# RWKV quarters: k's first tile of the next quarter in steps through joins and sums, k's second in its old place, and e with a shared stationary block

## The chip, the cores and the metric

One core of one Trainium2 chip runs the whole program. The metric is the device time of one execution in microseconds (us). Three runs of the kernel before took 1518.77, 1523.55 and 1524.56; the median is 1523.55.

## The reference

Two transformer blocks over x of [1, 512, 1024]. The second block's first half is what the change touches: h = rms_norm(x); z = h @ w_in; then RWKV-7 time mixing over 16 heads of 64 channels:

```python
prev = jnp.pad(z, ((0, 0), (1, 0), (0, 0)))[:, :-1]
z = z + (prev - z) * mu
r, k, v, wd, ad, gd = split_cols(z, RWKV_SPLIT)          # 1024, 1024, 1024, 64, 64, 160
decay = jnp.exp(-jnp.exp(w_log))                         # from wd
a = jax.nn.sigmoid(a0 + ad @ a2)
kk = heads(k * k_k); kk = kk / jnp.maximum(jnp.sqrt(jnp.sum(kk * kk, -1, keepdims=True)), 1e-12)
k = k * (1.0 + (a - 1.0) * k_a)
# scan over 512 tokens, per head, state 64x64:
sa = einsum('bhvk,bhk->bhv', state, -kk_t)
state = state * w_t + sa[..., None] * (kk * a)_t + v_t[..., None] * k_t
y_t = einsum('bhvk,bhk->bhv', state, r_t)
```

Behind it stand a group norm of y, a bonus term and a gate; then sparse attention (whose first projections are "kcvc"), the merge, and a feed-forward part. The first block comes before all this.

## The kernel before, in words

All arithmetic is fp32. A projection is computed as three fp32r matmuls for each of eight slices of 128 channels: high part by high, high by low, low by high (`mm3`). A weight piece of 1024 rows by 128 columns is loaded by SyncE into a ring of three slots, ScalarE copies its high part (`stream_more`, to `weights_hi`), VectorE subtracts to get the low part (`weights_lo`), and TensorE takes the pieces in order (`take_piece`). A job j is one use of a PSUM bank: TensorE claims it (`claim`, waits until the bank's previous use is read), fills it, and one engine reads it and gives it back. Jobs are numbered in an order written out by hand, and bank use goes round the eight banks in that order.

The RWKV part runs in four quarters q = 0 to 3 of four heads each. Every engine has its own program, in order. On TensorE a quarter is: the short products decay and a (four); k's second tile (`J[q, "k", 1]`, 24 matmuls of 512 columns); r's first tile; "ss", thin sums of k's squares by head (`by_head`), which need ScalarE's squares of both mixed k tiles; r's second tile; v's tiles with short products in between; the gram products; the inverse of a triangular 64x64 block for each chunk of 64 tokens, by doubling (`pair_of_tiles`, jobs "pa" and "pd", the last being "pd" 3); then the **joins** of blocks (`join`, jobs "mu" and "my", levels 0 and 1, two halves g), with the transposes "ta", the products "x0", the gates and the transposes "out" of the quarter before; then w, e, s; then the first k tile of the next quarter (`j_next`; behind quarter 3 the first "kcvc" tile) in eight steps of one slice (`some_channels`) between the **state chain's** seven steps, each of which waits for VectorE's state of the step before; y's products lie between too. w multiplies by blocks of x_a; e multiplies each stationary block `w_a[.., DH:P]` by `br` and by `b_tok`, in separate products; s and y sum over chunks.

ScalarE's program at the turn of a quarter: copy y's first half, mix k's first tile (`mix_of`: it reads the bank), copy y's second half, split r's first piece, square y, then the sigmoids of decay and a, the square of k's first tile, the mix of k's second, the split of r's second piece, the square of k's second. VectorE: mixes, sums, the running sum of decay (`tensor_tensor_scan`), the low parts. Ahead of e VectorE makes the low parts of both pieces of the next k (`stream_to(next_k)`). GpSimd does the masks of the blocks and the gate of the output.

Nearly all matmuls carry line 861 (the helper `mm`) and transposes line 874, so rows are told apart by form and time. In the trace each fp32 product has two load records and two matmul records; an fp32r one has one of each. In the trace quarter 2's joins run from 549 to 561, its e from 564 to 567, its state chain to 583, and quarter 3 starts there.

Of the kernel before, what the change touches and what calls it, by code (L numbers as in the profile page):

```python
# [102 lines left out]
def build_program(nc, d, x_saved, fc_saved, out):  # L103

    with ExitStack() as ctx:
# [138 lines left out]
        v_tok, b_tok, k_tok = (view(at + 1024 * n, TT, 256) for n in range(3))  # L244
        at += 3072
        bonus, last_p, kk_stat = (view(at + 16 * n, 16) for n in range(3))
        at += 48
        gram, ba = view(at, TT, 4, 192), view(at + 3072, TT, 4, DH)
        pw_even, invt, e_late, inv = (view(at + 4096 + 1024 * n, TT, 4, DH) for n in range(4))
# [167 lines left out]
        for q in range(4):  # L417
# [3 lines left out]
            job(q, "k", 1)  # L421
# [19 lines left out]
            for g in range(2):  # L441
                job(q, "pd", g, 3)
            def joins(kind, lev, g):
                for n in range(2):
                    job(q, kind, g, n, lev)
# [22 lines left out]
            if q < 3:  # L468
                job(q + 1, "k", 0)
# [40 lines left out]

        full = [sem(f"bank_full{b}") for b in range(BANKS)]
        free = [sem(f"bank_free{b}") for b in range(BANKS)]

        def bank_use(j):
# [3 lines left out]
            b, n = (j - first_of_all_banks) % BANKS, (j - first_of_all_banks) // BANKS  # L518
            return b, n + ((first_of_all_banks - b + FEW_BANKS - 1) // FEW_BANKS if b < FEW_BANKS else 0)
# [338 lines left out]
        def _(pe):  # L858
# [370 lines left out]
            for q in range(4):  # L1229
# [6 lines left out]
                to_channels(J[q, "k", 1], h_both)  # L1236
# [71 lines left out]
                for g in range(2):  # L1308
                    wait_read(pe, J[q, "pa", g, 2])
                    wait_read(pe, J[q, "pd", g, 2])  # L1310
                    pair_of_tiles(J[q, "pd", g, 3], g, pw_odd, invt)
                for g in range(2):
# [3 lines left out]
                for n in range(2):  # L1316
                    transposes(J[q, "ta", n], [a_r[:, n, c, 0, :] for c in range(TT)])
                pe.wait_ge(sem("inv_turned"), 4 * q + 1)
                joined(q, "mu", 0, 0)
                join(q, "my", 0, 0, inv, mid)  # L1320
                pe.wait_ge(sem("v_centred"), q + 1)
                for n in range(2):
                    claim(pe, J[q, "x0", n])
                for c in range(TT):
                    for x in range(2):
                        wait_read(pe, J[q, "gram", c, x])
                    for x in range(2):
                        for n in range(2):
# [3 lines left out]
                            if c == TT - 1 and x == 1:  # L1332
                                fill(j, ins)
                pe.wait_ge(sem("inv_turned"), 4 * q + 2)
                joined(q, "mu", 0, 1)
                join(q, "my", 0, 1, inv, mid)
                for g in range(2):
# [8 lines left out]
                if q:  # L1346
                    rwkv_out(q - 1)

# [16 lines left out]
                gates_of(q, 2)  # L1365
                for kind in ("tb", "tk"):
                    for n in range(2):
                        wait_read(pe, J[q, kind, n])
                for g in range(2):
# [4 lines left out]
                    for c in (2 * g, 2 * g + 1):  # L1374
                        for m in range(2):
                            for n in range(2):
                                at_ = 256 * m + P * n + DH * (c % 2)
                                for z in range(2):
                                    j = J[q, "e", g, z]
# [1681 lines left out]
```

## Time and profile before

| | |
|---|---|
| median of three runs | 1523.55 us |
| profiled execution, whole time | 1519.72 us |
| its span | 1517.9 us |
| mean granted TensorE clock | 0.993 |
| TensorE matmul busy | 1476.1 us, 97% |
| VectorE busy | 911.2 us, 60% |
| ScalarE busy | 695.3 us, 46% |
| GpSimd busy | 119.0 us, 8% |

A row of the timeline has a start, a busy time, the engine and line, the operation, output and inputs by name, sizes, a count, and in brackets the idle time before it with what ended it. PE is TensorE's matmuls, PEld its weight loads, DVE VectorE, ACT ScalarE, POOL GpSimd, SPq SyncE's queue. "issue" is time for which the profile shows no wait. A row of the chain has a start, a length and the engine that held it.

### The profile page before, as it was taken

What the parts mean: (1) busy time and instruction counts of PE and PEld (TensorE: products, weight loads), DVE (VectorE), ACT (ScalarE), POOL (GpSimd) and SP (SyncE); (2) the same over time, 40 slices, a digit from 0 to 9 for tenths busy, and PEclk for the clock granted to TensorE, in tenths of its full rate; (3) what the DMA queues carried; (4) which work ended last, traced back from release to release, by engine and by line L of the source; (5) the groups of instructions that cost most, each with busy time, mean ns of one, the idle gap of its engine ahead of it and who ended that gap; (6) DMA issues with size and microseconds to landing.
All of it is one profiled execution on the core that took longest, in us unless ns stands there. A gap on an engine that the chain in (4) does not pass through costs nothing.

```text
span 1517.9 us, 31464 instructions
## 1 busy us (share of the span) xinstructions
PE 1476.1 (97%) x13362; PEld 1203.7 (79%) x13362; DVE 911.2 (60%) x1725; ACT 695.3 (46%) x1283; POOL 119.0 (8%) x78
## 2 busy tenths in 40 slices
PE   6999999999999999999999999999999999999998
PEld 5877868778688787878787777888887888888886
DVE  4658475558576685852358996442455777777223
ACT  5563275464352645333338997322253333334132
POOL 0004000002224042330000000000000000000000
PEclk9999999999999999999999999999999999999999
DMA  6232205331110111116220001323341323232231
GB/s 220 85 112 84 84 29 182 114 111 38 30 58 10 56 39 48 40 30 156 83 84 29 2 2 43 111 83 111 139 139 43 111 84 111 84 111 83 98 111 70
DMA packets 110970, 123.68 MB, mean 81 GB/s; under 512 B 22344, under 2 KB 94664, under 8 KB 110448
## 3 DMA queue, kind: packets, MB, share of 16 engines
q1 hardware_dynamic: 107904, 114.26, 24.0%
q10 hardware_dynamic: 2928, 7.41, 1.4%
q8 instruction: 107, 1.75, 0.5%
q14 instruction: 31, 0.25, 0.1%
HBM read 117.45 MB, written 4.21 MB: 80 GB/s over the span
## 4 chain that ended last, share of the span: by engine, by line
PE 85%; ACT 5%; DVE 5%; issue 2%; DMA 1%; SPq 1%; POOLq 0%; POOL 0%; DVEq 0%; ACTq 0%
PE bank L861 81%; PE bank L874 4%; ACT arena L1584 3%; DVE arena L2223 1%; ACT L1584 1%; DVE weights_lo L2223 1%; ACT weights_hi L1584 1%; DMA weights<-in_w_in 1%; SPq L806 1%; DVE arena L2589 0%; DVE arena L2226 0%; DVE arena L2397 0%; DMA arena<-in_c_v_mask 0%; ACT extra L1584 0%; DVE arena L2313 0%
## 5 line engine op out<-in xcount | busy, mean ns | idle before, releaser
L1584 ACT ACTIVATE arena<-bank 128x512 f32<-128x512 f32 (+5 forms) x415 | 215.8, 553 | 475.0 <-PE bank L861 437.5
L861 PE MATMUL bank<-h_hi,weights_hi 128*128 128x512 f32 x1000 | 400.3, 400 | 3.5 <-DVE weights_lo L2223 2.9
L861 PE MATMUL bank<-h_lo,weights_hi 128*128 128x512 f32 x1000 | 391.3, 391 | 0.0
L861 PE MATMUL bank<-h_hi,weights_lo 128*128 128x512 f32 x1000 | 391.1, 391 | 0.0
L2223 DVE TENSOR_TENSOR weights_lo<-weights,weights_hi 128x1024 fp32r<-128x1024 f32 x179 | 220.4, 1234 | 267.2 <-ACT weights_hi L1584 258.4
L861 PE MATMUL bank<-arena 64*64 64x64 f32 (+6 forms) x6978 | 304.2, 250 | 14.1 <-issue 7.5
L861 PEld LDWEIGHTS bank<-arena 64*64 64x64 f32 (+3 forms) x6978 | 236.6, 140 | 78.5 <-issue 65.7
L1584 ACT ACTIVATE weights_hi<-weights 128x1024 fp32r<-128x1024 f32 x179 | 188.4, 1054 | 150.7 <-PE bank L861 149.1
L861 PEld LDWEIGHTS bank<-h_hi,weights_hi 128*128 128x128 f32 x1000 | 188.8, 189 | 51.3 <-DVE weights_lo L2223 6.2
L861 PEld LDWEIGHTS bank<-h_hi,weights_lo 128*128 128x128 f32 x1000 | 188.7, 189 | 40.2
L861 PEld LDWEIGHTS bank<-h_lo,weights_hi 128*128 128x128 f32 x1000 | 189.0, 189 | 36.5
L1584 ACT ACTIVATE arena<-arena,stat 128x128 f32<-128x128 f32 (+4 forms) x172 | 101.2, 596 | 16.9 <-PE bank L861 10.0
L2223 DVE TENSOR_TENSOR arena<-bank,arena 128x512 f32<-128x512 f32 (+3 forms) x120 | 63.9, 567 | 50.6 <-ACT arena L1584 35.9
L874 PE MATMUL bank<-const,arena 128*128 128x128 f32 x552 | 72.5, 278 | 0.9 <-issue 0.9
L861 PE MATMUL bank<-weights_hi,act_hi 128*128 128x512 f32 x176 | 68.5, 389 | 0.0
L861 PE MATMUL bank<-weights_lo,act_hi 128*128 128x512 f32 x176 | 68.5, 389 | 0.0
L861 PE MATMUL bank<-weights_hi,act_lo 128*128 128x512 f32 x176 | 68.5, 389 | 0.0
L874 PEld LDWEIGHTS bank<-const,arena 128*128 128x128 f32 x552 | 60.3, 141 | 9.9 <-issue 7.8
L2226 DVE SCALAR_TENSOR_TENSOR ff_c<-arena,par,ff_c 128x512 f32<-128x512 f32 x88 | 66.2, 752 | 3.1
L2313 DVE CUSTOM_DVE_ANT_0 arena<-bank,arena 128x128 f32<-128x128 f32 (+3 forms) x144 | 61.8, 486 | 9.2 <-PE bank L861 7.0
L2230 DVE TENSOR_SCALAR arena<-arena,stat 128x512 f32<-128x512 f32 (+4 forms) x174 | 60.3, 406 | 1.8
L2231 DVE TENSOR_SCALAR ff_c<-arena,par 128x512 f32<-128x512 f32 x44 | 24.1, 547 | 61.3 <-ACT arena L1584 60.9
(192 smaller groups left out, 1669.7 us busy)
## 6 DMA issues: line engine op xcount, KB each, us to landing
weights<-in_w_in SPq DMA_DIRECT2D x38, 1024.0 KB, 5.3
weights<-in_ffn_up SPq DMA_DIRECT2D x22, 1024.0 KB, 5.1
weights<-in_ffn_down SPq DMA_DIRECT2D x10, 1024.0 KB, 5.1
weights<-in_w_out SPq DMA_DIRECT2D x4, 1024.0 KB, 5.1
arena<-in_w_out SPq DMA_DIRECT2D x4, 1024.0 KB, 9.2
weights<-in_w_in SPq DMA_DIRECT2D x16, 256.0 KB, 5.0
weights<-in_w_branch_rwkv SPq DMA_DIRECT2D x4, 1024.0 KB, 5.1
weights<-in_w_branch_nsa SPq DMA_DIRECT2D x4, 1024.0 KB, 5.1
```

The costliest lines, as they stand in the source:

```text
L806: sp.dma_start(dst, src).then_inc(sem("loaded_" + name), 16)
L861: return pe.matmul(o, w, x, start=first, stop=last)
L874: ins = pe.transpose(ps(j)[:, i * P:(i + 1) * P], t, ident)
L1584: return act.activation(o, i, f, **kw)
L2223: return dve.tensor_tensor(o, a, b, op)
L2226: return dve.scalar_tensor_tensor(o, a, s, b, op0, op1)
L2230: return dve.tensor_scalar(o, a, s1, None, op0)
L2231: return dve.tensor_scalar(o, a, s1, s2, op0, op1)
L2313: ins = dve.tensor_tensor_reduce(out=unit(probs, 4 * s + n)[:, 0:w], in0=ps(j)[:, at_:at_ + w], in1=table, scale=1.0, scalar=3.0e38, op0=A ...
```

## The change

- The first k tile of the next quarter (behind quarter 3 the first "kcvc" tile) is claimed and started behind "pd" 3, and its eight steps go before the joins, behind "ta", around "x0", before and behind the later joins, behind the gates, and before s.
- The second k tile takes the place in the state chain that the first had; at the start of quarters 1 to 3 there is no k tile any more. Behind quarter 3 the second "kcvc" tile is in that place.
- VectorE makes the low part of the first piece between the bonus copy and the sums of "pd" 3, and that of the second ahead of e.
- Banks: an explicit plan replaces the rotation; the banks of the two k tiles are held out of it (the first until the state chain's last job, the second until r's first tile), and the others go round.
- e: one stationary block is multiplied by two blocks of 64 columns in one product (`b_and_br`: a view with both, in b_tok and gram), where it was two products; VectorE reads the two halves of the result the other way round.

```diff
+        def b_and_br(c, h):
+            first = b_tok_at + c * 256 + h * DH
+            apart = gram_at + (4 * c + h) * 192 - first
+            return view(first, 2, apart)[:, :, 0:DH]
...
             twice(q, "decay", "a")
-            job(q, "k", 1)
+            if q == 0:
+                job(q, "k", 1)
...
+            if q < 3:
+                job(q + 1, "k", 0)
...
             if q < 3:
-                job(q + 1, "k", 0)
+                job(q + 1, "k", 1)
...
+        held = {J[q, "k", 0]: J[q - 1, "st"] for q in range(1, 4)}
+        held.update({J[q, "k", 1]: J[q, "r", 0] for q in range(1, 4)})
+        held[base["kcvc"]] = J[3, "st"]
...
+        for j in claims:
+            b = rotation.pop(0)
+            placed[j] = b, uses_of[b]
+            uses_of[b] += 1
+            if j not in held:
+                rotation.append(b)
+            if j in given_back:
+                rotation.append(placed[given_back[j]][0])
...
-                to_channels(J[q, "k", 1], h_both)
+                if q == 0:
+                    to_channels(J[q, "k", 1], h_both)
...
                     pair_of_tiles(J[q, "pd", g, 3], g, pw_odd, invt)
+                j_next = [J[q + 1, "k", n] if q < 3 else base["kcvc"] + n for n in range(2)]
+                w_next = take_piece()
+                claim(pe, j_next[0])
+                some_channels(j_next[0], w_next, (0,))
...
                     transposes(J[q, "ta", n], [a_r[:, n, c, 0, :] for c in range(TT)])
+                some_channels(j_next[0], w_next, (1,))
...
                 join(q, "my", 0, 0, inv, mid)
+                some_channels(j_next[0], w_next, (2,))
...
+                some_channels(j_next[0], w_next, (3,))
                 pe.wait_ge(sem("inv_turned"), 4 * q + 2)
...
                 join(q, "my", 0, 1, inv, mid)
+                some_channels(j_next[0], w_next, (4,))
...
                     rwkv_out(q - 1)
+                some_channels(j_next[0], w_next, (5,))
...
                 gates_of(q, 2)
+                some_channels(j_next[0], w_next, (6,))
...
-                        for m in range(2):
-                            for n in range(2):
-                                at_ = 256 * m + P * n + DH * (c % 2)
...
-                                        ins = mm(ps(j)[both[x], at_:at_ + DH], w_a[both[z], c, h, DH:P],
-                                                 b_tok[both[z], c, h * DH:(h + 1) * DH] if m else br[both[z], c, h, :])
...
+                                o = ps(j).rearrange("p (m r) -> p m r", m=2)[:, :, at_:at_ + DH]
...
+                                    ins = mm(o[both[x]], w_a[both[z], c, h, DH:P], b_and_br(c, h)[both[z]])
...
                 gates_of(q, 3)
+                fill(j_next[0], some_channels(j_next[0], w_next, (7,)))
...
-                j_next = J[q + 1, "k", 0] if q < 3 else base["kcvc"]
                 w_next = take_piece()
-                claim(pe, j_next)
-                some_channels(j_next, w_next, (0,))
+                claim(pe, j_next[1])
+                some_channels(j_next[1], w_next, (0,))
...
-            for n in range(1, 4):
+            for n in range(2, 4):
                 to_channels(base["kcvc"] + n, h_both)
...
                 read(j, dve.tensor_copy(bonus, ps(j)[:, 0:16]))
+                stream_to(next_k, 0)
```

## Rows read from the trace of the kernel before

**Rows 1.** The page: lines of its first, third and fourth parts.
```profile
PE 1476.1 (97%) x13362; PEld 1203.7 (79%) x13362; DVE 911.2 (60%) x1725; ACT 695.3 (46%) x1283; POOL 119.0 (8%) x78
...
q8 instruction: 107, 1.75, 0.5%
...
PE 85%; ACT 5%; DVE 5%; issue 2%; DMA 1%; SPq 1%; POOLq 0%; POOL 0%; DVEq 0%; ACTq 0%
```

**Rows 2.** The chain of waits, 540 to 605: start, length, what held it.
```profile
583.02 0.13 ACT arena L1584
...
602.65 1.24 DVE weights_lo L2223
...
603.93 1.21 PE bank L861 x4
```

**Rows 3.** The timeline of TensorE's weight loads, 582 to 605.
```profile
584.77 0.19 PEld L861 LDWEIGHTS bank<-h_hi,weights_hi 128*128 128x128 f32 x1 [0.76 <-issue]
...
596.00 1.86 PEld L861 LDWEIGHTS bank<-const,arena 128*128 128x128 f32 x16 [0.43 <-ACT arena L1584]
```

**Rows 4.** The chain of waits, 670 to 705, behind quarter 3.
```profile
695.56 5.71 DMA arena<-in_c_v_mask
```

**Rows 5.** Weight loads of quarter 2, 546 to 573, from the pair sums to y.
```profile
547.31 2.56 PEld L861 LDWEIGHTS bank<-arena 64*64 64x64 f32 x96
550.25 0.56 PEld L861 LDWEIGHTS bank<-arena 64*64 64x64 f32 x32 [0.38 <-DVE arena L2223]
...
554.91 0.22 PEld L861 LDWEIGHTS bank<-arena 64*64 64x64 f32 x4 [0.52 <-DVE arena L2223]
556.36 1.34 PEld L861 LDWEIGHTS bank<-arena 64*64 64x64 f32 x32 [1.22 <-issue]
...
561.36 1.74 PEld L861 LDWEIGHTS bank<-arena 64*64 64x64 f32 x64 [0.17 <-DVE arena L2223]
563.27 0.73 PEld L861 LDWEIGHTS bank<-arena 128*128 128x128 f32 x4 [0.17 <-issue]
564.33 3.01 PEld L861 LDWEIGHTS bank<-arena 64*64 64x64 f32 x132 [0.33 <-issue]
567.67 0.21 PEld L861 LDWEIGHTS bank<-arena 64*64 64x64 f32 x8 [0.33 <-issue]
...
569.41 0.25 PEld L861 LDWEIGHTS bank<-extra,arena 64*64 64x64 f32 x8
569.73 0.19 PEld L861 LDWEIGHTS bank<-h_hi,weights_hi 128*128 128x128 f32 x1
569.84 0.19 PEld L861 LDWEIGHTS bank<-h_lo,weights_hi 128*128 128x128 f32 x1
570.07 0.19 PEld L861 LDWEIGHTS bank<-h_hi,weights_lo 128*128 128x128 f32 x1
570.62 1.02 PEld L861 LDWEIGHTS bank<-extra,arena 64*64 64x64 f32 x63 [0.36 <-issue]
```

**Rows 6.** Weight loads, 527 to 533: a step behind transposes.
```profile
527.27 0.19 PEld L861 LDWEIGHTS bank<-h_hi,weights_hi 128*128 128x128 f32 x1
...
528.17 1.02 PEld L861 LDWEIGHTS bank<-arena 64*64 64x64 f32 x64 [0.37 <-issue]
```

**Rows 7.** The timeline of ScalarE, 581 to 604: the turn to quarter 3.
```profile
582.07 0.60 ACT L1584 ACTIVATE extra<-bank 128x512 f32<-128x512 f32 x1 [13.69 <-PE bank L861]
583.02 0.60 ACT L1584 ACTIVATE arena<-bank 128x512 f32<-128x512 f32 x1 [0.36 <-PE bank L861]
```

**Rows 8.** The timeline of VectorE, 543 to 605.
```profile
548.58 0.69 DVE L2223 TENSOR_TENSOR arena<-arena,bank 128x512 f32<-128x512 f32 x1 [0.73 <-PE bank L861]
...
586.54 1.23 DVE L2223 TENSOR_TENSOR weights_lo<-weights,weights_hi 128x1024 fp32r<-128x1024 f32 x1 [1.56 <-ACT weights_hi L1584]
```

**Rows 9.** The waits, 300 to 700: total us, times, longest.
```profile
PE bank L861 <- issue: 8.5, 12, 1.4
```

**Rows 10.** Busy by stretch: length, engines (counts), granted clock, DMA share, GB/s.
```profile
461.00:462.00 1.00, 1.00 (x36) 0.85 (x30) 0.70 (x2) 0.00 (x0) 1.00 (x2) 0.50 0.00 0
```

## What the change does to the time: the prediction

> **What bounds the kernel now.** I read the chain that ended last first, because the page's busy shares mislead here: TensorE is 97% busy and 85% of the chain, so a shorter or longer TensorE looks like the time itself [rows 1]. The chain around the turn of a quarter says where that fails. It runs on TensorE through the state chain, then at 583.02 it leaves for ScalarE, goes to and fro between ScalarE and VectorE, ends on the low part of a weight piece at 602.65, and only at 603.93 is it TensorE's again [rows 2]. For 20.9 us (583.02 to 603.93) TensorE is busy and bounds nothing. The reader is to see that the matmuls of the second k tile (now the first thing after decay and a) and of r's first tile lie in this stretch: k's second tile begins at 584.77, and the sums "ss" begin at 596.00, behind a wait for ScalarE [rows 3]. The same row stands in the three quarters 1 to 3, at 417.41, 507.24 and 596.00 in the trace, each time with 0.43 idle. After the last quarter it is the same: the chain goes over the loads of the next stage, the last of which lands after 5.71 us, at 701.27, and TensorE's next work starts 0.04 behind it [rows 4]. Everywhere else in the quarters, from 603.93 on to the end of the state chain, the chain is TensorE, with short waits.
>
> **Part 1: the first k tile goes into joins and sums.** This adds 24 matmuls of 512 columns, in eight steps of three, to a stretch in which TensorE is the chain. In the old place a step between two groups of 64x64 products costs this: groups of eight loads follow each other every 0.12 (fifteen of them from 567.67 to 569.41), so the next could start at 569.53; it starts at 570.62, behind the step's three loads [rows 5]. That is 1.09, of which the streaming is 3 x 0.23 = 0.68 (its second and third load start 0.23 apart) and 0.41 is the switch to the full array and back; the 0.36 idle on the load row is part of it. Behind transposes, which use the full array already, a step costs 528.17 - 527.27 = 0.90 [rows 6]. In the new places steps 0, 2, 3 and 4 stand between 64x64 groups, step 5 behind the transposes of "out", and steps 1, 6 and 7 behind full-array work whose own switch back (about 0.1) was paid before. Sum: 4 x 1.09 + 0.90 + 3 x 0.80 = 7.66 us a quarter.
>
> The Trainium skill, TensorEngine Tiling (Array Packing), Key Properties, says that changing the tiling mode drains the engine. The row agrees: 0.41 of switch beside 0.68 of streaming. TensorE: Matmul & The Clock Gate, in its step on LDWEIGHTS, says that loads are pulled ahead of running matmuls where the row groups don't conflict or the background buffer is free; were that all, a step would cost 0.68 and the eight 5.5.
>
> What the steps fill, in quarter 2: 0.38 and 0.52, where TensorE waits for VectorE's sums, at 550.25 and 554.91 [rows 5]; about 0.25 inside the 96 loads at 547.31, where the first join waits for a VectorE sum that starts at 548.58 (0.69 long) [rows 5, 8]; and about 0.35 inside e, whose second half waits for the copies of w. The last is my estimate from the 3.01 of the 132 loads at 564.33, less 128 at the pace of 8 in 0.12 and less the gates' four loads, which took 0.73 at 563.27. Together 1.5. Left: 6.15.
>
> **Part 2: e with one stationary block for two products.** 64 products a quarter of 64 columns become 32 of 128 columns. The trace has that form: w, 64 loads in 1.74 [rows 5]. The 128 loads of e at 8 in 0.12 are 1.86. Gain 0.1, no more, because the columns streamed are the same. It also takes 128 instructions from a dense stretch (each product has two loads and two matmul records). Bounds: 0 and the whole 1.86 / 2 = 0.9, if loads alone set the pace. I take 0.1, from the row of w. Left: 6.05 a quarter.
>
> **Part 3: pauses that nobody explains.** Twelve times in 300 to 700, for 8.5 us in all, TensorE stops with no wait that the profile shows, mostly in the middle of a group [rows 9]; the row at 556.36, 1.22 of idle, is one [rows 5]. In the stretch from joins to e I count about 4.1 of idle load time in the four quarters, seven rows, the first at 378.17, the last at 647.34. If they come from the pace of instructions (107 packets carry 1.75 MB of them [rows 1]), steps of long matmuls relieve them; if not, they stay. Bounds 0 and -4.1; nearest row undecided, so half: -2.05. The Trainium skill, Runtime: NRT & Kernel Launch, Instruction fetch mechanics, speaks of blocks of 256 instructions whose fetching is mostly hidden; by it these pauses would not be fetches and would stay, and the sum would be 2 higher. Quarter 1 also ran at a granted clock of 0.50 (1.2 of 2.4 GHz) from about 460 to 463.5, behind the thin bonus sums [rows 10]; a step there makes TensorE fuller. At most 1.7 is to be had; I take 1.0.
>
> **Part 4: k's second tile leaves the start of the quarter.** It takes 5.5 us from TensorE (24 x 0.23), and it hid nothing but a wait. What is late next: ScalarE's run from 582.07 on [rows 7]. y's copy, the mix of k's first tile at 583.02, y's second copy, the high part of r's first piece, then squares, table load, decay and a, all without idle save 0.36 before 583.02, which is the wait for k's first tile. That wait goes, since the tile is done long before: -0.33 each in quarters 1 to 3, -1.0 in all. Nothing else in that run waits for TensorE. In place of k's second tile two waits open: r's first tile needs its low part, which VectorE makes at 586.54 for 1.23 [rows 8], so TensorE stands from 584.8 to about 587.5; and r done at 593.0 finds ss at 595.7. Together 5.3: the removed work comes back as waiting. Behind the last quarter the compression tiles lose one place, but TensorE then meets the loads that end at 701.3 [rows 4]: 0.
>
> **Part 5: edits at nothing.** One weight split on VectorE (1.23) moves ahead of the last pair sums. VectorE is idle 0.73 before 548.58 [rows 8] and some 0.2 before the next sum, so the second sum ends about 0.2 later, under the first step. If that cover were gone it would cost 1.2 a quarter. Ahead of e VectorE has one split instead of two; I see nobody waiting for it there. The k bank is held over joins, so seven banks rotate, six while both are held: each claim then needs the use seven back to be read. At the tightest, ta before the second my join, the reader is ScalarE, done 3 us before. 0, bound 0.5 a quarter. SyncE's queue order doesn't change; ScalarE's program doesn't change.
>
> **The sum.** 4 x 6.05 = 24.2; +0.2, as quarter 0 has no "out" before step 5 (1.09 for 0.90); -2.05 pauses; -1.0 clock in quarter 1; -1.0 at the starts; 0 at the end: +20.3. The profiled execution took 1519.7 (span 1517.9 and 1.8 around it), so 1540.0; the median of three is 1523.55, 3.8 above it, and +20.3 on that gives 1543.9. I forecast **1543.5**.
>
> **Rivals.** (a) **The starts were TensorE's after all**, and k's second tile is worth its 5.5 each, with 1.7 at the end: 3 x 5.2 more and 1.7, so +3, 1527. For: the ss row has only 0.3 or so between the last r matmul and the wait's end. Against: rows 2, which hold TensorE out of the chain for 20.9 us three times. 8%. (b), the faster side: **the joins are a chain of latencies, not of TensorE's work.** Its place is the stretch from the pair sums to s, where each join waits for a sum or a transposition of the one before. Were that the pace, the steps would lie in the waits and cost nothing: -0.4 (e), -4.1 (pauses), -1.0 (clock) and -1.0 (starts) make -6.5, 1517; with a little of (a) it is past -7.6. It decides from the point where the waits reach 7.66 a quarter. Against: rows 5 show 1.5 of waits and one pause of 1.2 in 20.36. 5%. (c) **The clock falls in the new idle places**: before ss two waits of 2.7 and the 1.9 of thin ss products. The fall in quarter 1 stood behind thin products too. At half speed for some 3.5 us r's second tile loses up to 1.7, less the 0.4 that TensorE waits anyway for v's piece: +1.3 to 1.7 a quarter; with the pauses kept, +27, 1550. 20%. (d) **The relief is larger**: all pauses go and switches are shorter by half: 4 x 5.2 - 4.1 - 2: +14.5, 1538. It lies inside the forecast's range. (e) The change doesn't do what it says, if the split or a claim holds step 0: then 1.2 a quarter more, 1548, 3%, also inside.
>
> **Chances.** Forecast (1533 to 1549) 65% with (d) and (e), (c) 20% (1549 to 1556), (a) 8%, (b) 5%, the rest beyond. Range 1532 to 1556. About 0.5% (7.6 us) is what a measurement of this kernel can tell from no change: faster 0.04, same 0.10, slower 0.86.
>
> **What would show it.** Right: the chain at a quarter's start again ScalarE and VectorE for about 20.6 us; TensorE idle there by 5 us a quarter in two pieces, the first released by weights_lo, the second by ScalarE; the stretch from the pair sums to the first s product 24 to 26 us (20.36 now, 547.31 to 567.67 [rows 5]); e's loads 64 in about 1.75. Wrong: ss earlier by more than 1 us against y's copy, which would mean (a); a stretch hardly longer than 20.4, (b); a granted clock of 0.5 behind ss, (c).

## The result and the profile after

The changed kernel took 1541.82 us (median of 4 runs, 1541.36 to 1542.79) beside 1521.63 (4 runs, 1518.77 to 1524.56) for the kernel before: a ratio of 1.013, 95% interval 1.0109 to 1.0151, or +20.2 us. The forecast was 1543.5 in a range of 1532 to 1556. The profiled execution of after took 1542.8, with a span of 1541.0 and a mean granted clock of 0.983; before it was 1517.9 and 0.993.

The page of after, lines of its first and fourth parts, beside [rows 1]:

```profile
PE 1488.3 (97%) x13106; PEld 1207.6 (78%) x13106; DVE 914.5 (59%) x1725; ACT 694.8 (45%) x1283; POOL 123.8 (8%) x78
...
PE 85%; DVE 7%; ACT 4%; issue 2%; DMA 1%; SPq 1%; POOLq 0%; POOL 0%; DVEq 0%; ACTq 0%
```

As foretold, the page says little: 256 instructions fewer on TensorE (64 a quarter, from e), the same busy share, and 7% of the chain on VectorE where there was 5%. The place of the time shows when the span is cut at rows that both kernels have: the first load of the last pair sums ("pair"), the second group of s products ("s"), ScalarE's first copy of y ("y", rows 7's first), and the first product of the sums "ss". Sums over the quarters, us, from the starts of those rows:

| stretch | before | after | difference | the forecast's terms for it |
|---|---|---|---|---|
| start to the first pair | 367.9 | 372.9 | +5.0 | 0 |
| pair to s, four times | 81.7 | 100.1 | +18.4 | +21.3 |
| s to y (state chain), four | 58.4 | 55.2 | -3.2 | 0 |
| y to ss (turn), three | 41.8 | 40.4 | -1.4 | -1.0 |
| ss to the next pair, three | 122.4 | 125.7 | +3.3 | 0 |
| last y to the end | 845.7 | 846.8 | +1.1 | 0 |

The first line lies ahead of everything that the change touches. The trace of after has the clock at half for some 7 us from 199 on; the trace of before hasn't, but those of ten of the eleven kernels below, four built on before among them whose code is the same up to there, need 370.5 to 373.4. So before's own profile is a short one there, and the two traces differ by 23.1 where the medians differ by 20.2. The change itself is in the other five lines, +18.1 in all (from unrounded numbers). Of the last line's +1.1 nothing can be said: the kernels below need 843.1 to 846.9 from the last y to the end, four with before's code there 843.7 to 845.1.

Weight loads of after (start, length, load, idle before it and its releaser): quarter 2 from the wait of step 0 to y's products, then the turn to quarter 3. They answer to [rows 5] and [rows 3]:

```profile
565.00 0.19 PEld L893 LDWEIGHTS bank<-h_hi,weights_hi 128*128 128x128 f32 x1 [0.80 <-DVE weights_lo L2265]
565.89 1.02 PEld L893 LDWEIGHTS bank<-arena 64*64 64x64 f32 x64 [0.36 <-DVE arena L2265]
566.98 0.86 PEld L906 LDWEIGHTS bank<-const,arena 128*128 128x128 f32 x8
568.71 0.56 PEld L893 LDWEIGHTS bank<-arena 64*64 64x64 f32 x32 [0.37 <-issue]
570.23 1.02 PEld L893 LDWEIGHTS bank<-extra,arena 64*64 64x64 f32 x64 [0.36 <-issue]
...
583.58 1.74 PEld L893 LDWEIGHTS bank<-arena 64*64 64x64 f32 x64 [0.37 <-issue]
...
606.47 0.19 PEld L893 LDWEIGHTS bank<-h_hi,weights_hi 128*128 128x128 f32 x1 [3.32 <-DVE weights_lo L2265]
614.65 1.53 PEld L893 LDWEIGHTS bank<-const,arena 128*128 128x128 f32 x13 [2.84 <-ACT arena L1626]
```

Four things stand here. A step between 64x64 groups shows as 0.36 or 0.37 idle (its own loads fall into rows of other shapes). The 64 loads of e at 583.58 took 1.74, the form of w. At 606.47 and 614.65 are the two new waits of the turn, 3.32 for the low part and 2.84 for ScalarE. And at 565.00 step 0 waits 0.80 for a low part, which the forecast didn't have.

The chain of waits of after (start, length, what held it), over the end of quarter 2, beside [rows 2]:

```profile
561.61 1.14 DVE extra L2265
562.74 0.08 DVE arena L2749
562.83 2.13 DVE weights_lo L2265
564.96 0.04 issue
565.00 2.05 PE bank L893 x67
...
601.69 1.17 ACT arena L1626 x2
...
608.79 2.35 DVE arena L2631 x2
...
613.87 0.73 ACT arena L1626
614.65 19.41 PE bank L893 x108
```

The turn is again a chain of ScalarE and VectorE, from 601.17 (the end of TensorE's stretch) to the ss sums at 614.65. There it ends, after 13.5 us: in before it went on to the low part for v and was 20.9 us long [rows 2], and the prediction had named about 20.6 as a sign. Behind ss it is now TensorE's, for 19.41 us, at half clock at first (below). And a low part of 2.13, where such a split took 1.23 before [rows 2, 8], is now in the chain ahead of the joins, and with it VectorE's work before it, from 554.81 on.

The waits of after in 300 to 715 (engine and releaser: total us, times, longest), beside [rows 9], and two stretches of quarter 2's start (length; PE, PEld, DVE, ACT, POOL with counts; granted clock; DMA share; GB/s), beside [rows 10]:

```profile
PE bank L893 <- DVE weights_lo L2265: 14.1, 9, 3.4
PE bank L893 <- ACT arena L1626: 7.3, 3, 2.4
PE bank L893 <- issue: 1.1, 3, 0.7
```

```profile
519.00:520.00 1.00, 0.25 (x3) 0.25 (x3) 1.00 (x2) 0.98 (x2) 0.00 (x0) 1.00 0.00 0
522.00:523.00 1.00, 1.00 (x4) 0.91 (x5) 0.00 (x0) 1.00 (x2) 0.00 (x0) 0.50 0.00 0
```

The unexplained pauses are gone: 1.1 us where there were 8.5. The waits for ScalarE and the low parts are new. And behind them TensorE, busy again, works at 0.50 of its clock.

The questions for the chip: is the turn really not TensorE's; is the state chain, from which the steps were taken, TensorE's; what do the steps, the low part and the clock each cost; and what are the pauses.

### The profile page after: what moved, and what is told of

The parts are those of the page before. It is cut to its first block, busy times and chain, and to the rows that moved or that the text cites. A ratio compares the mean times of both kernels' runs of the same rounds, so it can differ in the third digit from the quotient of the medians.

```text
span 1541.0 us, 30952 instructions
## 1 busy us (share of the span) xinstructions
PE 1488.3 (97%) x13106; PEld 1207.6 (78%) x13106; DVE 914.5 (59%) x1725; ACT 694.8 (45%) x1283; POOL 123.8 (8%) x78
## 4 chain that ended last, share of the span: by engine, by line
PE 85%; DVE 7%; ACT 4%; issue 2%; DMA 1%; SPq 1%; POOLq 0%; POOL 0%; DVEq 0%; ACTq 0%
PE bank L893 81%; PE bank L906 4%; ACT arena L1626 2%; DVE arena L2265 2%; DVE weights_lo L2265 1%; DVE arena L2268 1%; DMA weights<-in_w_in 1%; SPq L838 1%; ACT L1626 1%; ACT weights_hi L1626 0%; DVE arena L2631 0%; DVE arena L2439 0%; DVE extra L2265 0%; DMA arena<-in_c_v_mask 0%; ACT extra L1626 0%
## 5 line engine op out<-in xcount | busy, mean ns | idle before, releaser
L893 PE MATMUL bank<-h_hi,weights_hi 128*128 128x512 f32 x1000 | 408.4, 408 | 16.8 <-DVE weights_lo L2265 15.7
L893 PE MATMUL bank<-h_lo,weights_hi 128*128 128x512 f32 x1000 | 395.5, 395 | 0.0
L2265 DVE TENSOR_TENSOR weights_lo<-weights,weights_hi 128x1024 fp32r<-128x1024 f32 x179 | 225.1, 1259 | 269.7 <-ACT weights_hi L1626 260.7
L893 PE MATMUL bank<-arena 64*64 64x64 f32 (+7 forms) x6722 | 301.5, 252 | 5.3 <-ACT arena L1626 3.5
L893 PEld LDWEIGHTS bank<-arena 64*64 64x64 f32 (+3 forms) x6722 | 232.9, 140 | 73.8 <-issue 63.7
L2273 DVE TENSOR_SCALAR ff_c<-arena,par 128x512 f32<-128x512 f32 x44 | 24.1, 547 | 61.2 <-ACT arena L1626 60.8
```

Source lines behind the costliest of these rows:

```text
L893: return pe.matmul(o, w, x, start=first, stop=last)
L2265: return dve.tensor_tensor(o, a, b, op)
L2273: return dve.tensor_scalar(o, a, s1, s2, op0, op1)
```

## The experiments

**1. k's second tile back at the quarter's start, nothing in the state chain.** The first k tile stays in the joins and sums, so 24 matmuls a quarter move from the state chain to the turn.

```
             twice(q, "decay", "a")
-            if q == 0:
-                job(q, "k", 1)
+            job(q, "k", 1)
...
-                    if m < 7:
-                        some_channels(j_next[1], w_next, (m,))
-                fill(j_next[1], some_channels(j_next[1], w_next, (7,)))
```

> The changed kernel with k's second tile back at the start of quarters 1 to 3 (and the second kcvc tile behind the state chain), so no steps lie in the state chain; k's first tile stays in the joins. My theory (the start of a quarter is bound by ScalarE and VectorE, the state chain by TensorE): the start takes back 5.5 us of TensorE work for nothing, y's copy to ss stays 13.5; the stretch from s to y's copy shrinks from 13.9 by 4 to 5 us in each of four quarters, and the clock falls behind ss go. Against the changed kernel -16 to -23, so about 1519 to 1526. Rival (the start belongs to TensorE): + 3 x 5.5 at the starts eats the gain, 1535 to 1542.

Measured: 1533.25, ratio to before 1.0078 (1.0057 to 1.0099), 8.6 under after, half of what I expected. Stretches beside after: s to y 52.2 (-2.9), y to ss 44.7 (+4.4), ss to the next pair 118.0 (-7.7), pair to s 100.8 (+0.6). So seven of the eight steps of every quarter, 19 us of streaming, left the stretch from s to y (the eighth lies behind y), and it shrank by 2.9. The time lies above the 1519 to 1526 of my theory and below the 1535 to 1542 of its rival. The chain of waits of this kernel says why (a stretch of quarter 2's state chain):

```profile
584.91 0.49 DVE arena L2257 x2
585.40 0.14 issue
585.53 0.46 PE bank L889 x11
586.00 0.03 issue
586.02 0.49 DVE arena L2257 x2
586.51 0.14 issue
586.64 0.68 PE bank L889 x8
587.33 0.03 issue
587.35 0.49 DVE arena L2257 x2
```

A turn of the state takes 1.11 (584.91 to 586.02) to 1.33: VectorE 0.49, TensorE 0.46 or more, and the ways between. Each turn waits for the one before. A step of 0.7 beside that lies nearly wholly in TensorE's own wait for VectorE. The sum of 2.9 hides two larger ones. From VectorE's first step of the state to y's copy every kernel here that has six steps there took 8.16 to 8.20 a quarter at whole clock; without them it took 7.18, 7.91, 7.61 and 6.90, 3.2 less in all, for 16 us of streaming. Ahead of the chain the first of the steps had cost its whole 1.05 a quarter, but where it had stood a pause without a wait came up in the y products, 1.0 to 1.4 in each quarter, 4.7 in all (0.3 in after). In quarter 0, where the clock was whole until near the end, s to y went from 13.8 to 12.9. In the three later quarters the thinner chain brought the clock to half, from 402, 491 and 586 on: the 0.68 at 586.64, beside 0.46 at 585.53, stands where the granted clock goes down (0.85 in 586 to 587, 0.50 in the next microsecond). In before and after, with steps in it, the chain of waits stays on TensorE through this stretch, and from that I took it as TensorE's. It is in the main a chain of latencies: six steps with 4.1 us of streaming cost about 1 in it, and they keep the clock up. The turn took the tile back for 1.5 a quarter at a clock partly at half, not for 5.5; in the third start, with the clock at half until 596.9, the chain of waits stays on TensorE through it.

**2. All eight steps in one place, ahead of w.**

```
-                some_channels(j_next[0], w_next, (5,))
+                fill(j_next[0], some_channels(j_next[0], w_next, (0, 1, 2, 3, 4, 5, 6, 7)))
```

(with the seven other sites taken away)

> The changed kernel with all eight steps of k's first tile together in front of w, behind the transposes of out; claim and weight wait stay where they were. My theory (each step pays 0.3 to 0.4 of switching): the stretch from the pair sums to s loses about 1.9 of switches a quarter and gets back 0.9 of waits for VectorE's sums: -1.0 each, -4 in all, 1538. Rival (steps between the groups are what keeps the unexplained pauses away): the pauses come back, 4 to 8 us in all, so +0 to +4, 1542 to 1546.

Measured: 1544.59, 1.0152 (1.0127 to 1.0176), 2.8 over after, as the rival had it. Seven places a quarter went, and pair to s still grew from 100.1 to 106.7. Loads and waits of this kernel:

```profile
568.63 1.05 PEld L893 LDWEIGHTS bank<-arena 64*64 64x64 f32 x64 [1.57 <-DVE weights_lo L2258]
...
573.74 0.19 PEld L893 LDWEIGHTS bank<-arena 64*64 64x64 f32 x3 [0.49 <-DVE arena L2258]
574.83 1.34 PEld L893 LDWEIGHTS bank<-arena 64*64 64x64 f32 x33 [0.89 <-issue]
```

```profile
PE bank L893 <- issue: 6.4, 9, 1.3
```

The pauses are back (6.4 against 1.1) and the waits are bare: 0.49 for a VectorE sum, and 1.57 to 1.70 in each quarter for the low part, where step 0 had waited 0.80 to 0.97. The steps' switches cost less than what the steps between the groups hide.

**3. GpSimd's two mask products wait for the low part of step 0.** GpSimd multiplies two 128x512 tiles by a mask just when VectorE makes that low part.

```
                         wait_full(pool, J[q, "bonus"])
+                        pool.wait_ge(w_lo, piece_of[J[q + 1, "k", 0] if q < 3 else base["kcvc"]] + 1)
```

> The changed kernel, in which GpSimd's two mask products beside the bonus wait until VectorE has made the low part of k's first piece. In the trace of the changed kernel that low part takes 2.20 beside them (1.23 elsewhere), and TensorE waits 0.8 to 0.97 for it in front of step 0, in each quarter. Theory (the two engines slow each other): the low part takes 1.23, the wait goes, -0.8 x 4 = -3.2 us. Rival (the low part is slow for its place, behind the bonus copy): it stays at 2.2 and the time stays, or grows by the delay of the masks, 0 to +2.

Measured: 1533.93, 1.0083 (1.0061 to 1.0106), 7.9 under after. GpSimd and VectorE in after, then in this kernel (start, length, instruction, idle before):

```profile
553.99 1.28 POOL L2222 TENSOR_TENSOR arena<-extra,arena 128x512 f32<-128x512 f32 x1
562.41 3.70 POOL L2222 TENSOR_TENSOR arena<-extra,arena 128x512 f32<-128x512 f32 x2 [7.13 <-PE bank L893]
```

```profile
562.74 2.20 DVE L2265 TENSOR_TENSOR weights_lo<-weights,weights_hi 128x1024 fp32r<-128x1024 f32 x1
```

```profile
556.62 1.22 DVE L2266 TENSOR_TENSOR weights_lo<-weights,weights_hi 128x1024 fp32r<-128x1024 f32 x1
```

```profile
557.98 2.58 POOL L2223 TENSOR_TENSOR arena<-extra,arena 128x512 f32<-128x512 f32 x2 [8.84 <-DVE weights_lo L2266]
```

Apart, the low part takes 1.22 and a mask product 1.28 or 1.29. Together, the ends follow if one stands still while the other runs: mask product 562.41 to 563.69 (its record ends at 563.87; in before this one is 1.39 to 1.64 long without a low part beside it), low part to 564.92 (measured 564.94), second mask product to 566.20 (measured 566.11). The Trainium skill, SBUF — State Buffer, "SBUF: two separate sides", states this: the port pair that VectorE and GpSimd share is an exclusive lock, taken for a whole instruction, and VectorE needs it when it has two inputs in SBUF. By that rule, and by these rows, the low part came 1.0 later than its own work. The stretch from pair to s is 96.7 here and 100.1 in after, 0.7 to 1.0 less in each quarter, 3.4 in all, and the wait of step 0 is gone. The other 4.5 of the difference is outside the place of the edit. The trace has less there in the head, behind ss and at the end, with fewer falls of the clock (the one of after at 769 is absent), but no run shows that the edit brought this about; I count 3.4 to the low part.

**4. Eleven matmuls in the wait ahead of ss.** They compute nothing that is used and fill 2.5 of the 2.84 us of waiting.

```
+                if q:
+                    claim(pe, J[q, "ss"])
+                    claim(pe, J[q, "r", 1])
+                    for _ in range(11):
+                        mm(ps(J[q, "r", 1]), h_hi[:, 0, 0:P], h_hi[:, 0, :])
                 pe.wait_ge(sem("kk_squares"), 2 * (q + 1))
```

> The changed kernel with eleven matmuls of 512 columns on old data in the wait before ss at the start of quarters 1 to 3 (they write the bank that r's second tile then starts afresh), so that TensorE doesn't idle there; ss should start when it did. In the changed kernel the granted clock is 0.50 behind ss in all three quarters, for 3.4 to 7 us. Theory (the idle time in front of ss brings the clock down): the clock stays at 1.00 there and ss to the pair products shrinks by about 1.1 us a quarter and more, -3 to -5 in all. Rival (the thin products of ss alone do it, or the waits of r's first tile): the falls stay, time within 1 us of the changed kernel.

Measured: 1535.64, 1.0091 (1.0069 to 1.0113), 6.2 under after. The same stretch of time as in after, columns as there:

```profile
522.00:523.00 1.00, 1.00 (x6) 0.84 (x5) 0.81 (x2) 0.98 (x2) 0.00 (x0) 1.00 0.00 0
```

Six matmuls in the microsecond instead of four, at the whole clock. No start has a fall behind ss in this trace, and ss to the next pair takes 119.5 instead of 125.7. One start, the third, has a fall ahead of ss, from 601.7 for 3.4 us, and there ss comes 1.5 later than in the other two. More work on TensorE made the kernel faster: the idle time in front of the thin ss products cost nothing by itself, and about 6 through the clock behind it (5 in the stretch from ss to the pair sums in experiments 9 and 10, where no start has a fall).

**5. Before, with k's second tile at the start made of one of eight weight slices** (quarters 1 to 3; the product is so not the reference's). It takes 21 matmuls of 0.23 from each of three starts, 14.4 us.

```
-                to_channels(J[q, "k", 1], h_both)
+                if q == 0:
+                    to_channels(J[q, "k", 1], h_both)
+                else:
+                    w_k = take_piece()
+                    claim(pe, J[q, "k", 1])
+                    fill(J[q, "k", 1], mm3(ps(J[q, "k", 1]), [v[:, 0, :] for v in w_k], [v[:, 0, :] for v in h_both],
+                                           True, True))
```

> The kernel before, in which k's second tile at the start of quarters 1 to 3 is computed from one of its eight weight slices (3 matmuls for 24, so 4.8 us less of TensorE work a quarter; the values of k are then not the reference's). Nothing else moves. My theory (the start is bound by ScalarE and VectorE): y's copy to ss stays 13.9, the time stays or grows by falls of the clock behind ss (1 to 2 us a quarter, as in the changed kernel): 1521 to 1527. Rival (TensorE's work counts there): 3 x 4.8 less, 1507.

Measured: 1522.52, 1.002 (1.0008 to 1.0031): 14.4 us less of TensorE's work, and 2.6 us slower.

```profile
594.81 0.19 PEld L861 LDWEIGHTS bank<-h_hi,weights_hi 128*128 128x128 f32 x1 [2.50 <-DVE weights_lo L2229]
...
602.99 1.20 PEld L861 LDWEIGHTS bank<-const,arena 128*128 128x128 f32 x9 [2.87 <-ACT arena L1590]
```

y to ss took 13.93, 13.94 and 13.93 in before and 13.94, 13.93 and 13.93 here. The removed work stands there as 2.50 and 2.87 of waiting. Behind ss the clock fell, as in after, and ss to the next pair took 4.0 more. Rival (a) is out.

**6. Before, with e's shared stationary block alone.**

```
...
-                                        ins = mm(ps(j)[both[x], at_:at_ + DH], w_a[both[z], c, h, DH:P],
-                                                 b_tok[both[z], c, h * DH:(h + 1) * DH] if m else br[both[z], c, h, :])
...
+                                    ins = mm(o[both[x]], w_a[both[z], c, h, DH:P], b_and_br(c, h)[both[z]])
```

> The kernel before with e's products sharing a stationary block, and nothing else of the change. My forecast took 0.1 us a quarter by the row of w (64 loads in 1.74): -0.4, no difference that can be measured. Rival (loads set the pace of e): -0.9 a quarter, -3.6. Second rival (128 instructions less in a dense stretch shorten the unexplained pauses, 8.5 us in the quarters): up to -3 more, seen as fewer pauses.

Measured: 1516.67, 0.9983 (0.9972 to 0.9994): -3.3, where I had taken -0.4 for the four quarters.

```profile
566.47 0.86 PEld L870 LDWEIGHTS bank<-arena 64*64 64x64 f32 x32 [0.33 <-issue]
567.62 0.89 PEld L870 LDWEIGHTS bank<-arena 64*64 64x64 f32 x32 [0.29 <-issue]
```

```profile
PE bank L870 <- issue: 5.8, 8, 1.3
```

The loads took what w's form says (0.86 + 0.89). The rest is elsewhere: the pauses went from twelve with 8.5 us to eight with 5.8. That is more than they differ between kernels with the same e: experiment 5, with before's e, has 9.0, and experiment 8, with this one, 5.8 again.

**7. Half of the steps moved.** k's second tile at the start as in before, four steps behind full-array work in joins and sums (0 behind ta, 1 behind out, 2 and 3 behind the gates), four in the state chain, e shared. The cut is against after.

```
+                some_channels(j_next[0], w_next, (0,))
...
-                    if m < 7:
-                        some_channels(j_next[1], w_next, (m,))
+                    if m in (2, 4, 6):
+                        some_channels(j_next[0], w_next, (3 + m // 2,))
```

> k's second tile at the start as in the kernel before; four of the eight steps of the first (slices 0 to 3) in the joins, in the places behind full-array work (behind ta, behind out, behind gates 2 and 3), the other four in the state chain (behind steps 2, 4, 6 and at its end); e shared, the low part of the first piece ahead of the pair sums, the bank plan of the changed kernel. Theory (a step costs 0.8 to 0.9 there and fills waits of VectorE; the state chain keeps enough long matmuls to hold the clock): the stretch from pair sums to s 22 to 22.5, s to y's copy 13, within 4 us of the kernel before, 1518 to 1525. Rival (any step outside the state chain costs its whole self, since the state chain is bound by its own latency): + 4 x 2, 1529, with the state chain as long as before.

Measured: 1523.97, 1.0024 (1.001 to 1.0038), 7.3 over experiment 6. In the trace (which at 1530.6 lies 6.6 above the median, with three falls of the clock between 582 and 680, so that its lengths are upper ends) pair to s took 96.3, 16.0 more than in experiment 6, and s to y 54.1, 3.3 less. Sixteen steps cost at most 1.0 each where they went to, the low part's time included (2.21 at 553.17, as in after), and gave 0.2 each where they came from. The time lies in the 1518 to 1525 of my theory, but not its parts: pair to s is 24.1 a quarter and not 22 to 22.5, though here too the low part is waited for, 0.95 to 1.71 a quarter. The small gain in the state chain agrees with experiment 1.

**8. Experiment 6, with ScalarE's square of y behind the sigmoids of the next quarter's start.** In before the square stood ahead of the table load, in the chain of the turn.

```
+                if q:
+                    for x in range(2):
+                        wait_read(act, J[q - 1, "y", x])
+                    run(sq_q, y_q, ACT.Square).then_inc(sem("gn_squared"), 1)
...
```

> The kernel before with e shared and with ScalarE's square of y (1.04 us, between y's copies and the sigmoids of decay and a) moved behind the sigmoids in the starts of quarters 1 to 3. It shortens the chain that I hold for the bound there. Theory: ss can start up to 1 us earlier, but r's first tile then binds it, so y's copy to ss 13.6 (-0.3), and v's low part comes 1 us sooner, ss to the pair sums -0.5: about -0.8 a quarter over what e shared gives, -2.4. Rival (TensorE is the bound at the start): no change beyond e shared.

Measured: 1513.45 (1511.63 to 1515.32), 0.9954 (0.9941 to 0.9967): 6.5 under before and 3.2 under experiment 6 (expected 2.4), the fastest of all. ScalarE's timeline and the chain of waits of this kernel:

```profile
584.75 1.06 ACT L1592 ACTIVATE weights_hi<-weights 128x1024 fp32r<-128x1024 f32 x1
585.82 1.28 ACT L1592 ACT_TABLE_LOAD   x1
587.12 2.42 ACT L1592 ACTIVATE arena<-bank,par 128x512 f32<-128x512 f32 x4
589.41 1.08 ACT L1592 ACTIVATE arena<-extra 128x1024 f32<-128x1024 f32 x1
```

```profile
571.53 0.82 issue
572.35 40.54 PE bank L870 x288
```

The square (589.41) now follows the table load. The chain stays on TensorE for 40.54 us from 572.35, over the whole turn. So the square's microsecond did not come off in full: y to ss shrank by 0.17 a quarter only, because k's second tile and r's first, then in the same stretch, become what is late next. ss to the next pair shrank by 0.75 more. This trace has no fall of the clock between 299 and 1145; here TensorE bounds the turn at whole clock, and nowhere else.

**9 and 10. After again, and after with both mends** (the waits of experiment 3 and the filler of experiment 4), side by side.

> The changed kernel itself once more, on the same chip as the two next to it, for their comparison and for the places where the granted clock falls. Expected 1536 to 1543 by all theories; the pair sums of quarter 0 (nothing of the change lies before them but their bank plan) start within 368 to 374.

> The changed kernel with both edits: GpSimd's masks wait for the low part, and eleven filler matmuls stand in the wait before ss. Theory (both prices are separate from the steps' own): the stretch from pair sums to s 24.2 a quarter, no fall of the clock behind ss, ss to the pair sums 40; against the changed kernel -3.5 and -4 to -6, together -8 to -9, about 1530 to 1533. What is left over the kernel before, some 10 us, is then the streaming of k's first tile. Rival (one of the gains of the single edits was chance, from falls of the clock elsewhere): less than -5.

Measured: 1540.73, 1.0137 (1.0116 to 1.0159), for after again, and 1530.99, 1.007 (1.0054 to 1.0086), with both: 9.7 less, where I had expected 8 to 9. The two apart had given 7.9 and 6.2, so 14.1, and some of that was chance. Side by side, pair to s took 100.0 and 96.7 (as in experiment 3), and ss to the next pair 125.8 and 120.9. In the trace of both mends no start has a fall of the clock, and the chain of waits is again as long as it was in before, 21.4 us from y's copy to the low part for v:

```profile
593.82 0.02 ACT extra L1631
...
613.93 1.24 DVE weights_lo L2271
...
615.21 9.94 PE bank L893 x65
```

What stays, 10.4 over before, is the price of the steps themselves, less the pauses.

**11. Experiment 6 with 128 waits a quarter in e that are met already.** If the pauses come from the pace at which TensorE's queue takes instructions, more instructions should bring more of them.

```
+                            for _ in range(16):
+                                have(pe, "const")
                             for z in range(2):
```

> The kernel with e shared (otherwise as before), with 128 waits more per quarter on a semaphore long reached, 16 ahead of each group of four stationary blocks of e. They do nothing but are instructions; e shared had taken 128 away. Theory (the pauses come from the supply of instructions in dense stretches): TensorE's unexplained pauses in 300 to 720 grow from 5.8 to 8 or more, and the time by 2 to 5 us, whatever a wait itself costs (seen as longer load groups in e). Rival (the pauses have another cause): the pauses stay at 5 to 6.5 and the time grows only by the waits' own issue time in e.

Measured: 1545.43, 1.0167 (1.0148 to 1.0187): 28.8 over experiment 6, 7.2 a quarter, where both the theory and its rival had far less. TensorE's waits without a releaser went from 5.8 us in 8 to 16.5 in 37, where the theory had 8 or more.

```profile
575.31 0.93 PEld L870 LDWEIGHTS bank<-arena 64*64 64x64 f32 x5 [1.47 <-issue]
...
582.53 0.24 PEld L870 LDWEIGHTS bank<-arena 64*64 64x64 f32 x8 [0.78 <-issue]
```

It doesn't decide. Rows such as 582.53, 0.78 ahead of a group, are the sixteen waits themselves: at whole clock the groups of eight loads have 0.63 to 0.78 of idle ahead of them in quarter 2 from there until the clock falls, 39 to 49 ns for each wait, and 37 such pieces are no longer pauses that nobody explains. The 7.2 a quarter would be 56 ns for each, but it also holds the clock, which in this trace falls to half behind the waits in all four quarters, for 6.8 or 10.2 us. One pause ahead of e is long (1.47 at 575.31), but experiment 6 and before have such ones too. Instructions that last 40 to 50 ns each are a cost by themselves and no test of a queue's supply.

## Why the prediction was right, and where two errors met

Time, sign and range held, and so did the main mechanism: TensorE's stretch from pair to s pays for the tile (24.4 to 25.3 a quarter, foretold 24 to 26), and the turn gives nothing back. The parts held unevenly.

**Part 1, the steps: right in kind, a little dear.** In after, the 32 loads at 568.71 go on at their own pace until 569.17, and the next group of 64x64 starts at 570.23, so a step costs 1.06 (I had 1.09). Behind full-array work a step adds 0.70: from the gates to e it was 1.06 before (563.27 to 564.33 [rows 5]) and is 1.76 now (581.82 to 583.58). I had 0.80, and 0.90 for step 5. Gross 4 x 1.06 + 4 x 0.70 = 7.04 a quarter, not 7.66. The switches agree with the rule from the Trainium skill, TensorEngine Tiling (Array Packing), Key Properties, that I had weighed, but only between 64x64 groups; where the array is whole already, streaming (0.68) is all. That a step would cost 0.68 everywhere is refuted by the 1.06.

**Part 2, e: the form right, the value low.** Loads 1.74 for 64, as in w. But e alone gave 3.3, not 0.4: the pauses fell with it, by 2.7. That the 3.3 is all of it I can't show, since the interval runs from 0.9 to 4.3.

**Part 3, the pauses: mis-sized.** I took half of 4.1. All of them went (8.5 to 1.1 in 300 to 700, the y products' included: those are 2.3 of the 3.2 between s and y, which I had at 0). With the steps in one place they are back (6.4), and with none in the state chain the y products' are (4.7). The fall of the clock in quarter 1, for which I took 1.0, went too, but pair to s had been only 0.3 to 0.8 longer there than in the other quarters of before, so it gave less than that. The reading that makes them fetches which nothing hides would fit; so would any limit on dense short instructions. Their cause stays open, and so does what the rule of the Trainium skill, Runtime: NRT & Kernel Launch, Instruction fetch mechanics, says of them.

**Part 4, the turn: right, behind it not.** 0.48 a quarter off y to ss (I had 0.33), two waits of 3.32 and 2.84 (I had 5.3 for the two), and experiment 5 holds the cause by itself: y to ss does not move when 4.8 us of TensorE's work leave it. The sign of about 20.6 us of ScalarE and VectorE did not come: the chain was theirs for 13.5, because from ss on TensorE at half clock was later than they were. With the filler it is 21.4 again (experiment 10). At the end of quarter 3 the loads hold: +1.1 with a fall of the clock at 769, against 0, and within what traces differ by there.

**Part 5, "edits at nothing": wrong.** I had VectorE idle around the first pair sum and put the moved split at 0, 1.2 if the cover failed. The split itself had cover; what I had not read is GpSimd's line. Beside its mask products the split takes 2.20, step 0 stands 0.80 to 0.97 for it, and the four quarters lose 3.4 (experiment 3). This is rival (e) in kind, to which I gave 3% and 1.2 a quarter. The bank plan, the other edit at 0, stands in no run by itself; the waits of after show none for a bank.

**The mechanism of rival (c) came true, its time of 1550 did not.** The clock fell behind ss at all three starts, and +1.3 to 1.7 each was what I had for it. The table shows +3.3 net; experiment 4 puts the falls at 6.2 and experiments 9 and 10 at 4.9 in this stretch, about my 4 to 5 or more, with pauses removed in the same stretch set against it. That all pauses would go was half of rival (d), and this is why (c) did not reach its 1550. Rival (a) fell with experiment 5. Rival (b) fell in its place: pair to s grew by 4.6 a quarter, most of the steps' length. But its mechanism, a chain of latencies in which steps cost nothing, is real in the neighbouring stretch, the state chain, which I had called TensorE's without a test. That did not falsify my sum, since the second tile took the first one's place there; it falsifies the picture in which work moved out of the state chain comes back as gain. In the chain itself six steps of 4.1 us gave about 1 (experiment 1).

So the sum came out for a mixed reason. Less than I had: steps 4 x 0.62 = 2.5, pauses in the joins 2.05, the state chain 3.2, the turn 0.4, together 8.2. More than I had: low part 3.4, clock behind ss 3.3 net, the end 1.1, together 7.8. Pair to s would by this be 21.3 - 2.5 - 2.05 + 3.4 = 20.2 longer and was 18.4; the 1.8 between I can't place (more cover by waits than the 1.5 a quarter I had, or more from e). That the median met the forecast so closely, +20.2 for +20.3, while the changed stretches of the traces give +18.1, is chance.

## What to carry to other kernels

A chain that names TensorE in every row doesn't say that TensorE's work is its pace: take the work away, or look at a variant without it. Here the same 24 long matmuls cost nothing at the turn (21 of them, experiment 5), about 1 us net in the state chain (experiment 1, quarter 0), and 4 to 5 between joins (experiment 10: 3.8 in pair to s, with 4.1 of pauses gone in the four quarters), so moving them from the first two to the third is a loss whatever becomes free. A wait that you open on TensorE ahead of thin products is paid again behind them, at half clock, and can be worth filling with dead work. And before an operation moves on VectorE, read GpSimd's line beside its new place.

## What the runs showed of the hardware

- A VectorE subtraction of 128x1024 with two SBUF inputs took 1.22 by itself and 2.20 beside GpSimd's products, and GpSimd's pair 3.70 instead of 2.58: they don't share, they take turns.
- The clock fell behind an idle stretch followed by thin products, in all three starts of after and of its repeat. Useless matmuls in that stretch (2.5 us a quarter) made the kernel 6.2 us faster in all (experiment 4).
- A wait on TensorE's queue that is met already took 39 to 49 ns in a dense stretch (sixteen of them 0.63 to 0.78 at whole clock, experiment 11).
- Long matmuls between groups of short ones took away 7.4 of 8.5 us of pauses that no wait explains, and the pauses came back where the long matmuls were taken out (experiments 1 and 2). The cause was not found.
- A state chain of small products that each wait for VectorE took 8.2 us with 4.1 us of long matmuls in it, and 6.9 to 7.9 without (experiment 1).
